# Eight-core hybrid decoder trunk: the DeltaNet mixer hands over after every instruction instead of after every stage

## The chip, the cores and the metric

The kernel runs on the eight cores of one Trainium2 chip. Each core works on one prompt of 2048 tokens (with 64 padded leading positions, 16 of them meta tokens) and on 16 short decode sequences of 4 tokens. The cores share no data and run the same program. The metric is the device time of the slowest core in microseconds (us).

## The reference

Two layers. In each, one input projection feeds four groups of heads. Group A is a gated DeltaNet with a short causal convolution; B, C and D are gated linear recurrences (HGRN2, GLA, RetNet). Their outputs are normalised per head, gated, projected, and a SwiGLU block follows. The parts that matter here, cut down:

```python
def _gla_chunk(s, inp):          # B, C, D, over 64 tokens
    q, k, v, g = inp
    b = jnp.cumsum(g, axis=1)
    att = jnp.einsum('bthk,bshk,btshk->bhts', q, k, dec)
    o = einsum(q * exp(b), s) + einsum(att, v)
    s_new = exp(b_last)[..., None] * s + einsum(k * exp(b_last - b), v)

def _delta_chunk(s, inp):        # A, over 64 tokens
    kk, qk = einsum(k, k), einsum(q, k)
    a_mat = where(strict, beta * dec * kk, 0.0)
    rhs = beta * (v - gam * einsum(k, s))
    u = triangular_solve(a_mat + eye(c), rhs)
    o = gam * einsum(q, s) + einsum(dec * qk, u)
    s_new = exp(b_last) * s + einsum(k * exp(b_last - b), u)
```

Before `_delta_chunk`, q, k and v of A go through the width-4 convolution and SiLU, and q and k are normalised to length one.

## The kernel before, in words

**Units.** The tokens of a core are cut into nine tiles: eight of 256 tokens, and a ninth with the last 64 prompt tokens and the 64 decode tokens. For each tile (`ti`) both layers (`l`) are done in turn, so there are 18 units of work. They follow each other strictly, since the states of all recurrences are carried from tile to tile and the second layer reads the first. A unit is: input projection, the four mixers, output projection, layer norm, the SwiGLU block, layer norm.

**What sets the order.** Nothing schedules this program. Every operation is issued where it stands in the Python code, into the in-order queue of its engine, by a `Tracker` that adds a semaphore wait where an operand was written or is still read by another instruction. All matmuls are line 135, all transposes line 139; activations are line 152, tensor-tensor line 155, tensor-scalar lines 164 and 165, scalar-tensor-tensor line 171, copies lines 175 and 176. One instruction that waits holds up all that stands behind it on its engine.

**The mixers as two generators.** `gen_A` issues DeltaNet, `gen_G` issues B, then C, then D, then the head norm of all three. A loop calls them in turn, one `next()` each, until both are used up:

```python
_gens = [gen_A(), gen_G()]
while _gens:
    for g_ in list(_gens):
        try:
            next(g_)
        except StopIteration:
            _gens.remove(g_)
```

What a generator issues between two `yield`s stands together in the queues; then the other one has its turn. `gen_A` has 72 yields in a unit of 256 tokens, `gen_G` has 63. In the two units of the ninth tile they are 54 and 51.

**The stages of A.** (1) Convolution of six 128-row blocks on VectorE (`cb` to `cs`, tiles `sb_fm`), four taps each, then SiLU on ScalarE. (2) Length normalisation of q and k, four blocks: square, a matmul with the block-ones matrix (`sb_fm,sb_c`), add, logarithm, exponential, product. (3) Gates: a matmul on `ba8`, then a chain of small operations on `s4g` and `s4q` (4 partitions). (4) For each of the two head pairs: masked copies, a transposing matmul of v (`sb_c,sb_bdt`, 64 columns), one block of small and full matmuls for each of four chunks (`sb_rowx`, `sb_ebl`, `sb_kTbd`, `sb_bdq`; here "row block"), masks on VectorE, and the inverse of the triangular matrix by five doublings (`sb_bdt` with `sb_bdt`: 56 matmuls in 14 groups of four). (5) For each of four chunks and two pairs, a chain of five matmuls with evacuations between them (`sb_kTbd`, `sb_TT`, `sb_att`, `sb_bdq`, `sb_kp`). Every float32 matmul is two entries in the profile, so a group of four is x8.

**The stages of G,** for each of B, C, D: for each head pair the decay sum (a scan and two subtractions on VectorE), three exponentials, six masked products (`sb_bdqG`, `sb_bdt`), score matmuls and transposes, a mask (`sb_attG`); then for each pair the state matmuls (`sb_kpG`), four state updates in a row (`sb_Sch`), eight output matmuls (`sb_attG` and `sb_bdqG`) and a copy to `o_allG`. Last comes the head norm: reduces and products on VectorE, then six slots of two masked copies, one matmul group and one product into `oT`.

After the loop, the head norm of A runs alone, and the output projection needs all of `oT`.

Of the kernel before, what the change touches and what calls it, by code (L numbers as in the profile page):

```python
# [321 lines left out]
def build_program(nlayers=NL, dbg=None):  # L322
# [59 lines left out]
    with st:  # L382
# [205 lines left out]
        for ti in range(NTILES):  # L588
# [36 lines left out]
            for l in range(nlayers):  # L625
# [198 lines left out]
                def gen_A():  # L824
                    for j in range(6):
# [5 lines left out]
                        T.ts(acc[:, 0:nreg], cb[j][:, 0:nreg], wtap(0), ALU.mult, eng="dve")  # L831
                        for tap in range(1, 4):
                            T.stt(acc[:, 0:nreg], cb[j][:, tap:tap + nreg], wtap(tap), acc[:, 0:nreg],
                                  ALU.mult, ALU.add, eng="dve")
                        if has_s:
                            av = acc[:, 64:128].rearrange("p (s t) -> p s t", t=4)
                            T.ts(av, cbs[j][:, :, 0:4], wtap(0), ALU.mult, eng="dve")
                            for tap in range(1, 4):
                                T.stt(av, cbs[j][:, :, tap:tap + 4], wtap(tap), av, ALU.mult, ALU.add, eng="dve")
                        T.act(cs[j][:, 0:nt], acc[:, 0:nt], AF.Silu)  # L840
                        yield
                        if has_s:
                            cst = tmpD()
                            T.copy(cst[:, 0:3], cb[j][:, nreg:nreg + 3], eng="dve")
                            T.copy(cst[:, 3:51].rearrange("p (s j) -> p s j", j=3), cbs[j][:, :, 4:7], eng="dve")
                            bt_ = bank("big")
                            T.transpose(bt_[0:51, 0:128], cst[:, 0:51], ident)
                            T.copy(cstage[0:51, j * 128:(j + 1) * 128], bt_[0:51, 0:128], eng="act")
                            if j == 5:
                                T.dma(convp_d[l], cstage[0:3, 0:768])  # L850
                                T.dma(convs_d[l].rearrange("s j f -> (s j) f"), cstage[3:51, 0:768])
                        else:
                            T.copy(hist[l][:, j, :], cb[j][:, nreg:nreg + 3], eng="dve")
                    for j in range(4):
# [367 lines left out]
```

How the kernel before makes its waits and increments, by code:

```python
    def _wait(self, e, tok):  # L55
        sem, val, src = tok
        k = (e, sem.name)
        if self.seen.get(k, 0) >= val:
            return
        self.seen[k] = val
        self.eng[e].wait_ge(sem, val)
        self.n_wait += 1
# [28 lines left out]
    def op(self, e, fn, reads, writes):  # L91
        rk, prk = [], []
        wk = [self._key(x) for x in writes]
        for x in reads:
            k = self._key(x)
            if k in wk:
                continue
            (prk if k[0].startswith("ps") else rk).append(k)
        self._deps(e, rk, wk, prk)
        ins = fn(self.eng[e])
        self.cnt[e] += 1
        ins.then_inc(self.sem[e], 1)
        self._commit((self.sem[e], self.cnt[e], e), rk + prk, wk)
        self.n_ins += 1
        return ins
# [1 line left out]
    def dma(self, out, in_, q="sp", **kw):  # L107
        ok = self._key(out)
        ik = self._key(in_)
        oap = out[0] if isinstance(out, tuple) else out
        iap = in_[0] if isinstance(in_, tuple) else in_
        i = self.dnext[q]
        self.dnext[q] = (i + 1) % N_DMA_SEMS
        sem = self.dsem[q][i]
        if self.dcnt[q][i] > 0:
            self._wait(q, (sem, self.dcnt[q][i], None))
        self._deps(q, [ik], [ok])
        ins = self.eng[q].dma_start(out=oap, in_=iap, **kw)
        self.dcnt[q][i] += 16
        ins.then_inc(sem, 16)
        self._commit((sem, self.dcnt[q][i], None), [ik], [ok])
        self.n_ins += 1
        return ins
```

## Time and profile before

| | us |
|---|---|
| median of two timed runs | 8544.46 (8526.81 and 8562.11) |
| the profiled execution | 8516.42 |
| its span, slowest core (core 6) | 8515.3 |
| spans of the eight cores | 8452.2 to 8515.3 |
| granted TensorE clock, mean of core 6 | 0.668 |
| busy over the span: TensorE, VectorE, ScalarE | 5547.4, 2979.4, 1858.0 |
| the chain that ended last: TensorE, VectorE, ScalarE, transfers, issue | 57%, 17%, 8%, 8%, 8% |

The profile is of one execution. Busy time on an engine is time in which it works on an instruction; PEclk is the TensorE clock that was granted, where 0.50 is the lower level (1.2 GHz) and 1.00 the upper (2.4 GHz). A number in square brackets at the end of a timeline row is the time for which the engine had been idle, and what released it.

### The profile page before, as it was taken

What the parts mean: (1) busy time and instruction counts of PE and PEld (TensorE: products, weight loads), DVE (VectorE), ACT (ScalarE), POOL (GpSimd) and SP (SyncE); (2) the same over time, 40 slices, a digit from 0 to 9 for tenths busy, and PEclk for the clock granted to TensorE, in tenths of its full rate; (3) what the DMA queues carried; (4) which work ended last, traced back from release to release, by engine and by line L of the source; (5) the groups of instructions that cost most, each with busy time, mean ns of one, the idle gap of its engine ahead of it and who ended that gap; (6) DMA issues with size and microseconds to landing.
All of it is one profiled execution on the core that took longest, in us unless ns stands there. A gap on an engine that the chain in (4) does not pass through costs nothing.

```text
span 8515.3 us, 109013 instructions; the slowest of 8 cores (8452.2 to 8515.3 us)
## 1 busy us (share of the span) xinstructions
PE 5547.4 (65%) x31440; PEld 4580.2 (54%) x31440; DVE 2979.4 (35%) x7529; ACT 1858.0 (22%) x4248; POOL 105.0 (1%) x120
## 2 busy tenths in 40 slices
PE   4757667675767676775767676667767575765554
PEld 3646556564656565654656465656556364643433
DVE  2414233333324243333333242424233333334243
ACT  2112121212121221213121212222121313121111
POOL 1110000000000000000000000000000000000000
PEclk7676666666676767676676667666666667665656
DMA  9991212112030302121120303031212203031413
GB/s 137 108 171 28 88 51 67 63 50 91 9 122 1 118 23 91 39 82 59 35 95 26 115 1 124 6 102 39 91 39 74 67 11 120 11 118 29 135 26 107
DMA packets 351701, 589.31 MB, mean 69 GB/s; under 512 B 128546, under 2 KB 212918, under 8 KB 351116
## 3 DMA queue, kind: packets, MB, share of 16 engines
q1 hardware_dynamic: 218188, 527.70, 19.5%
q0 software_dynamic: 132928, 54.63, 7.5%
q8 instruction: 266, 4.36, 0.2%
q14 instruction: 319, 2.61, 0.1%
HBM read 620.12 MB, written 71.39 MB: 81 GB/s over the span
## 4 chain that ended last, share of the span: by engine, by line
PE 57%; DVE 17%; ACT 8%; DMA 8%; issue 8%; DVEq 1%; ACTq 0%; SPq 0%
PE ps L135 55%; DMA sb_slab<-wslab 6%; DVE sb_fm L155 4%; DVE sb_bdt L164 2%; ACT sb_fm L152 2%; PE ps L139 1%; ACT L152 1%; DVE sb_fm L171 1%; ACT sb_bdt L152 1%; ACT sb_xT L152 1%; DMA sb_o_allG<-xp 1%; ACT sb_x1T L152 1%; DVE sb_bdt L155 1%; DVEq L61 1%; DVE sb_fm L186 1%
## 5 line engine op out<-in xcount | busy, mean ns | idle before, releaser
L135 PE MATMUL ps<-sb_x1Tb,sb_slab 128*128 128x256 bf16 (+1 forms) x6336 | 818.7, 299 | 385.9 <-ACT sb_x1Tb L152 291.5
L135 PEld LDWEIGHTS ps<-sb_x1Tb,sb_slab 128*128 128x128 bf16 x6336 | 653.6, 109 | 552.8 <-issue 428.1
L135 PE MATMUL ps<-sb_c,sb_bdt 128*128 128x64 f32 x2176 | 475.4, 390 | 727.4 <-DVE sb_bdt L164 548.0
L135 PEld LDWEIGHTS ps<-sb_c,sb_bdt 128*128 128x128 f32 x2176 | 433.1, 295 | 807.8 <-issue 807.8
L135 PE MATMUL ps<-sb_xTb,sb_slab 128*128 128x256 bf16 (+3 forms) x4608 | 687.7, 320 | 246.2 <-ACT sb_xTb L152 201.5
L135 PEld LDWEIGHTS ps<-sb_xTb,sb_slab 128*128 128x128 bf16 (+1 forms) x4608 | 516.8, 119 | 397.6 <-issue 277.5
L135 PE MATMUL ps<-sb_bdt 128*128 128x128 f32 x3808 | 570.6, 311 | 61.7 <-ACT sb_bdt L175 53.3
L135 PEld LDWEIGHTS ps<-sb_bdt 128*128 128x128 f32 x3808 | 531.7, 222 | 97.2 <-issue 93.1
L135 PE MATMUL ps<-sb_fm,sb_c 128*128 128x256 f32 (+1 forms) x1008 | 307.1, 445 | 356.8 <-DVE sb_fm L155 218.2
L175 ACT COPY sb_bdt<-ps 128x512 f32<-128x512 f32 (+1 forms) x405 | 218.2, 539 | 1271.8 <-PE ps L135 1245.0
L135 PE MATMUL ps<-sb_fm,sb_slab 128*128 128x256 bf16 (+1 forms) x3168 | 401.1, 293 | 68.1 <-DMA sb_slab<-wslab 63.5
L155 DVE TENSOR_TENSOR sb_fm<-ps,sb_fm 128x256 bf16<-128x256 f32 (+1 forms) x396 | 162.4, 410 | 784.7 <-PE ps L135 778.4
L135 PEld LDWEIGHTS ps<-sb_fm,sb_c 128*128 128x128 f32 x1008 | 204.1, 224 | 427.5 <-issue 405.9
L152 ACT ACTIVATE sb_fm<-ps 128x256 f32<-128x256 f32 (+1 forms) x666 | 242.1, 372 | 857.1 <-PE ps L135 835.2
L135 PEld LDWEIGHTS ps<-sb_fm,sb_slab 128*128 128x128 bf16 x3168 | 320.0, 107 | 146.2 <-issue 89.2
L152 ACT ACT_TABLE_LOAD x217 | 278.4, 1283 | 286.2 <-PE ps L135 137.4
L135 PE MATMUL ps<-sb_c,sb_rowx 4*128 4x1 f32 (+1 forms) x1088 | 267.6, 355 | 89.6 <-DVE sb_rowx L155 89.6
L135 PEld LDWEIGHTS ps<-sb_c,sb_rowx 4*128 4x128 f32 x1088 | 252.0, 316 | 106.0 <-issue 100.3
L152 ACT ACTIVATE sb_fm<-sb_fm 128x256 f32<-128x256 f32 (+1 forms) x576 | 213.5, 400 | 414.2 <-DVE sb_fm L164 112.9
L175 ACT COPY sb_sm<-ps 128x64 f32<-128x64 f32 x272 | 57.8, 212 | 957.8 <-PE ps L135 926.6
L155 DVE TENSOR_TENSOR sb_bdt<-ps,sb_bdt 128x512 f32<-128x512 f32 (+2 forms) x225 | 137.3, 610 | 357.4 <-PE ps L135 356.5
L135 PE MATMUL ps<-sb_bdqG,sb_bdt 128*128 128x128 f32 x816 | 145.6, 334 | 114.2 <-DVE sb_bdt L171 114.2
(234 smaller groups left out, 8144.4 us busy)
## 6 DMA issues: line engine op xcount, KB each, us to landing
sb_slab<-wslab SPq DMA_DIRECT2D x720, 512.0 KB, 4.3
sb_slab<-wslab SPq DMA_DIRECT2D x288, 352.0 KB, 3.9
wslab<-w_in POOLq DMA_DIRECT2D x28, 512.0 KB, 60.5
wslab<-w_g POOLq DMA_DIRECT2D x22, 512.0 KB, 103.0
wslab<-w_u POOLq DMA_DIRECT2D x22, 512.0 KB, 104.1
wslab<-w_d POOLq DMA_DIRECT2D x32, 352.0 KB, 54.2
sb_o_allG<-xp SPq DMA_DIRECT2D x15, 512.0 KB, 3.7
y_p<-sb_o_allG SPq DMA_DIRECT2D x15, 512.0 KB, 2.6
```

Source lines behind the costliest of these rows:

```text
L61: self.eng[e].wait_ge(sem, val)
L135: return self.op("pe", lambda e: e.matmul(out, lhsT, rhs, start=start, stop=stop), [lhsT, rhs], [out])
L139: return self.op("pe", lambda e: e.transpose(out, in_, ident), [in_, ident], [out])
L152: return self.op("act", lambda e: e.activation(out, in_, func, **kw), rd, [out])
L155: return self.op(eng, lambda e: e.tensor_tensor(out, in0, in1, op), [in0, in1], [out])
L164: return self.op(eng, lambda e: e.tensor_scalar(out, in0, s1, None, op0), rd, [out])
L171: return self.op("dve", lambda e: e.scalar_tensor_tensor(out, in0, scalar, in1, op0, op1), rd, [out])
L175: return self.op(eng, lambda e: e.copy(out, in_), [in_], [out])
L186: return self.op("dve", lambda e: e.reciprocal(out, in_), [in_], [out])
```

## The change

`gen_A` gets a `yield` after nearly each single instruction. No instruction is added, taken away or altered, and neither are `gen_G`, the loop that calls the two, or any buffer. Sections that a helper issues (the decay sum of the gates, the sample-state helpers) stay in one piece. Counted from the code, `gen_A` now has 443 yields in a unit of 256 tokens (before 72) and 341 in the units of the ninth tile (before 54). `gen_G` keeps its 63 and 51. The diff, cut to its pattern:

```diff
                         T.ts(acc[:, 0:nreg], cb[j][:, 0:nreg], wtap(0), ALU.mult, eng="dve")
+                        yield
                         for tap in range(1, 4):
                             T.stt(acc[:, 0:nreg], cb[j][:, tap:tap + nreg], wtap(tap), acc[:, 0:nreg],
                                   ALU.mult, ALU.add, eng="dve")
+                            yield
...
                         sq = tmpD()
                         T.tt(sq[:, 0:nt], cs[j][:, 0:nt], cs[j][:, 0:nt], ALU.mult, eng="dve")
+                        yield
                         b = bank("big")
                         T.matmul(b[:, 0:nt], C("bones"), sq[:, 0:nt])
                         yield
                         T.ts(sq[:, 0:nt], b[:, 0:nt], NORM_EPS, ALU.add)
+                        yield
                         T.act(sq[:, 0:nt], sq[:, 0:nt], AF.Ln)
+                        yield
...
                             for c in range(nch):
                                 T.matmul(Q1[:, c * 128:(c + 1) * 128], MT[:, c, :], Mm[:, c, :])
+                                yield
                             if j < 5:
                                 for c in range(nch):
                                     T.matmul(Q2[:, c * 128:(c + 1) * 128], Mm[:, c, :], MT[:, c, :])
+                                    yield
...
                             T.matmul(BD[:, 64:128], TT[pr][:, c, :], tr[:, 0:64])
+                            yield
                             u = next_sm()
                             T.copy(u[:, 0:64], BD[:, 64:128], eng="act")
                             yield
```

How the instructions stand now is best seen in three places of the first unit. The first is on TensorE, where A's normalisation and gates lead into its first row block. Before, from the second state matmuls of mixer B on:

```order
L135 MATMUL ps<-sb_vpB,sb_kpG 128x64 x4
L135 MATMUL ps<-sb_fm,sb_c 128x256
L135 MATMUL ps<-sb_ba,sb_c 4x256
L135 MATMUL ps<-sb_c,sb_bdt 128x64 x4
L135 MATMUL ps<-sb_c,sb_rowx 128x1 x3
```

The same place of A in the changed kernel:

```order
L135 MATMUL ps<-sb_vpD,sb_attG 128x64
L135 MATMUL ps<-sb_Sch,sb_bdqG 128x64
L135 MATMUL ps<-sb_fm,sb_c 128x256
L135 MATMUL ps<-sb_c,sb_bdt 128x64 x12
L135 MATMUL ps<-sb_ba,sb_c 4x256
L135 MATMUL ps<-sb_c,sb_bdt 128x64 x16
L135 MATMUL ps<-sb_c,sb_rowx 128x1 x3
```

The gates' matmul (`sb_ba`) stood in mixer B, and now it stands behind all of B, C and D, in the middle of G's head norm: 24 of the 28 matmuls around it are the head norm's six slots, and the last four are A's own. From the row block on, no matmul of G is left.

The second place is on TensorE too, at the doublings of A's first head pair. Before:

```order
L139 MATMUL ps<-sb_c,sb_bdt 128x128 x4
L135 MATMUL ps<-sb_bdt 128x128 x24
L135 MATMUL ps<-sb_bdqG,sb_bdt 128x128 x4
L139 MATMUL ps<-sb_c,sb_bdt 128x128 x4
L135 MATMUL ps<-sb_bdt 128x128 x24
L135 MATMUL ps<-sb_bdqG,sb_bdt 128x128 x4
```

In the changed kernel:

```order
L135 MATMUL ps<-sb_rowx,sb_c 128x128
L139 MATMUL ps<-sb_c,sb_bdt 128x128 x4
L135 MATMUL ps<-sb_bdt 128x128 x56
L139 MATMUL ps<-sb_c,sb_kTbd 128x128 x4
L135 MATMUL ps<-sb_c,sb_bdt 128x64 x4
```

Score matmuls of G stood between the doublings; now the 56 stand in one row.

The third place is on VectorE, around G's first state updates (`sb_Sch`). Before, they stood behind all of A's convolution, which was issued in blocks of four taps, as here around the masked products of G:

```order
L176 COPY sb_hist<-sb_fm 128x3
L164 TENSOR_SCALAR sb_fm<-sb_fm,sb_pp 128x256
L171 SCALAR_TENSOR_TENSOR sb_fm<-sb_fm,sb_pp 128x256 x3
L171 SCALAR_TENSOR_TENSOR sb_bdqG<-sb_fm,sb_c 128x4x64
L171 SCALAR_TENSOR_TENSOR sb_bdt<-sb_fm,sb_c 128x4x64 x2
```

In the changed kernel:

```order
L155 TENSOR_TENSOR sb_attG<-ps,sb_c 128x512
L171 SCALAR_TENSOR_TENSOR sb_fm<-sb_fm,sb_pp 128x256
L171 SCALAR_TENSOR_TENSOR sb_Sch<-sb_Sp0B,sb_eblc,ps 128x64
L171 SCALAR_TENSOR_TENSOR sb_fm<-sb_fm,sb_pp 128x256
L171 SCALAR_TENSOR_TENSOR sb_Sch<-sb_Sch,sb_eblc,ps 128x64 x2
L176 COPY sb_hist<-sb_fm 128x3
L171 SCALAR_TENSOR_TENSOR sb_Sch<-sb_Sch,sb_eblc,ps 128x64
```

The taps (`sb_fm<-sb_fm,sb_pp`) stand one by one between G's operations and reach on through mixers B and C.

## Rows read from the trace of the kernel before

**Rows 1.** One tile, `sb_nstatA`: count, ns least/median/most, first and last start.

```profile
L799 DVE TENSOR_REDUCE sb_nstatA<-sb_bdt x18: 421/686/686, 383.6 to 8394.5; 128x8 f32<-128x512 f32 x16, 128x4 f32<-128x256 f32 x2
```

**Rows 2.** Timeline, VectorE: first convolution and first head-norm reduce of one unit.

```profile
3956.80 0.34 DVE L164 TENSOR_SCALAR sb_fm<-sb_fm,sb_pp 128x256 f32<-128x256 f32 x1
...
4187.32 0.69 DVE L799 TENSOR_REDUCE sb_nstatA<-sb_bdt 128x8 f32<-128x512 f32 x1
```

**Rows 3.** Windows of that unit: stretch, length, busy by engine, PEclk, DMA.

```profile
3957.00:4006.00 49.00, 14.86 (x66) 11.10 (x66) 30.90 (x80) 20.18 (x42) 0.00 (x0) 0.60 0.06 21
4006.00:4039.00 33.00, 30.57 (x124) 27.33 (x124) 9.19 (x20) 2.60 (x7) 0.00 (x0) 0.50 0.00 1
4039.00:4061.00 22.00, 21.21 (x156) 20.45 (x156) 10.07 (x22) 9.19 (x21) 0.00 (x0) 0.87 0.00 1
4138.00:4174.00 36.00, 17.17 (x71) 15.60 (x70) 16.95 (x42) 1.42 (x7) 0.00 (x0) 0.50 0.00 1
4197.00:4390.00 193.00, 128.62 (x946) 103.31 (x944) 52.09 (x126) 51.06 (x103) 0.00 (x0) 0.85 0.42 137
```

**Rows 4.** Timeline: decay sum, exponentials, products, scores of one head pair (G).

```profile
3972.20 0.06 DVE L179 MEMSET sb_fm<- 128x1 f32 x1
...
3973.84 1.28 ACT L152 ACT_TABLE_LOAD   x1 [1.08 <-DVE sb_fm L155]
...
3978.14 0.87 DVE L171 SCALAR_TENSOR_TENSOR sb_bdt<-sb_fm,sb_c 128x256 f32<-128x256 f32 x2
...
3984.28 1.91 PE L135 MATMUL ps<-sb_bdqG,sb_bdt 128*128 128x128 f32 x8
```

**Rows 5.** Timeline: output matmuls (first, last), state matmuls, state updates (G).

```profile
4012.87 0.69 PE L135 MATMUL ps<-sb_vpB,sb_attG 128*128 128x64 f32 x2
...
4015.91 0.63 PE L135 MATMUL ps<-sb_Sch,sb_bdqG 128*128 128x64 f32 x2
...
4021.20 1.97 PE L135 MATMUL ps<-sb_vpB,sb_kpG 128*128 128x64 f32 x8
...
4127.16 0.66 DVE L171 SCALAR_TENSOR_TENSOR sb_Sch<-sb_Sch,sb_eblc,ps 128x64 f32<-128x64 f32 x2
```

**Rows 6.** Timeline, VectorE: head norm of G, its start and two output slots.

```profile
4138.21 0.68 DVE L790 TENSOR_REDUCE sb_nstatG<-sb_o_allG 128x8 f32<-128x512 f32 x1
...
4157.58 0.81 DVE L164 TENSOR_SCALAR sb_bdt<-sb_o_allG,sb_c 128x256 f32<-128x256 f32 x2
...
4160.98 0.81 DVE L164 TENSOR_SCALAR sb_bdt<-sb_o_allG,sb_c 128x256 f32<-128x256 f32 x2
```

**Rows 7.** Timeline: gates of A to its first matmul, then two row blocks.

```profile
3998.55 0.34 DVE L164 TENSOR_SCALAR sb_s4g<-sb_s4g,sb_nA 4x256 f32<-4x256 f32 x1 [0.61 <-ACT sb_s4g L152]
...
4006.27 1.94 PE L135 MATMUL ps<-sb_c,sb_bdt 128*128 128x64 f32 x8 [9.75 <-ACT sb_bdt L152]
...
4024.69 1.41 PE L135 MATMUL ps<-sb_c,sb_rowx 4*128 4x1 f32 x6 [1.52 <-DVE sb_rowx L155]
...
4029.26 1.27 PE L135 MATMUL ps<-sb_c,sb_rowx 4*128 4x1 f32 x6
```

**Rows 8.** Timeline, TensorE: last row block, transposes, doublings of A.

```profile
4033.11 0.79 PE L135 MATMUL ps<-sb_rowx,sb_c 4*128 4x128 f32 x2
...
4037.30 1.06 PE L139 MATMUL ps<-sb_c,sb_bdt 128*128 128x128 f32 x4
...
4039.18 7.43 PE L135 MATMUL ps<-sb_bdt 128*128 128x128 f32 x40 [0.82 <-ACT sb_bdt L175]
...
4109.23 3.19 PE L135 MATMUL ps<-sb_bdt 128*128 128x128 f32 x24 [1.49 <-ACT sb_bdt L175]
```

**Rows 9.** Timeline, TensorE: same matmul of A in two chunk steps.

```profile
4177.77 0.66 PE L135 MATMUL ps<-sb_sm,sb_TT 128*128 128x64 f32 x2 [0.90 <-DVE sb_sm L164]
...
4182.56 0.66 PE L135 MATMUL ps<-sb_sm,sb_TT 128*128 128x64 f32 x2 [0.90 <-DVE sb_sm L164]
```

**Rows 10.** Timeline, VectorE, unit 17: sample state of A after its load.

```profile
7914.08 0.69 DVE L155 TENSOR_TENSOR sb_vexp<-ps,sb_c 128x512 f32<-128x512 f32 x1 [10.57 <-PE ps L135]
```

More of the change, by code:

```diff
@@ L860, in gen_A @@
                         T.ts(sq[:, 0:nt], b[:, 0:nt], NORM_EPS, ALU.add)
+                        yield
                         T.act(sq[:, 0:nt], sq[:, 0:nt], AF.Ln)
+                        yield
                         T.act(sq[:, 0:nt], sq[:, 0:nt], AF.Exp, scale=-0.5)
+                        yield
                         if j < 2:
                             T.stt(cs[j][:, 0:nt], cs[j][:, 0:nt], 0.125, sq[:, 0:nt], ALU.mult, ALU.mult, eng="dve")
+                            yield
                         else:
                             T.tt(cs[j][:, 0:nt], cs[j][:, 0:nt], sq[:, 0:nt], ALU.mult, eng="dve")
+                            yield
                     r4 = slice(0, 4)
@@ L869, in gen_A @@
                     T.matmul(b[0:4, 0:nt], c8[:, 0:4], ba8[:, 0:nt])
+                    yield
                     T.act(s4g[:, 0:nt], b[0:4, 0:nt], AF.Exp, bias=pp4[:, 2 + l:3 + l])
+                    yield
                     T.ts(s4g[:, 0:nt], s4g[:, 0:nt], 1.0, ALU.add)
+                    yield
                     T.act(s4g[:, 0:nt], s4g[:, 0:nt], AF.Ln)
+                    yield
                     T.ts(s4g[:, 0:nt], s4g[:, 0:nt], nA[:, l:l + 1], ALU.mult)
+                    yield
                     T.act(s4q[:, 2, 0:nt], ba8[0:4, 0:nt], AF.Exp, scale=-1.0)
+                    yield
                     T.ts(s4q[:, 2, 0:nt], s4q[:, 2, 0:nt], 1.0, ALU.add)
+                    yield
                     T.recip(s4q[:, 2, 0:nt], s4q[:, 2, 0:nt])
+                    yield
                     bT4 = s4q[:, 0, :]
@@ L908, in gen_A @@
                             T.matmul(P5[:, c * 8 + 0:c * 8 + 1], Betax, ones4)
+                            yield
                             T.matmul(P5[:, c * 8 + 1:c * 8 + 2], Gamx, ones4)
+                            yield
                             T.matmul(P5[:, c * 8 + 2:c * 8 + 3], Wx, ones4)
+                            yield
                             if kind == "r":
                                 T.matmul(P5[:, c * 8 + 3:c * 8 + 4], hsel(pr), ebl4[:, c:c + 1])
+                                yield
                             else:
                                 T.matmul(P5[:, c * 8 + 3:c * 8 + 4], hsel(pr), ebl4[:, 4:5])
+                                yield
                                 T.matmul(P5[:, 64:80], hsel(pr), ebl4[:, 4:20])
+                                yield
                             T.matmul(P1[:, cc], hsel(pr), Bx, start=True, stop=False)
+                            yield
                             T.matmul(P1[:, cc], NBx, hsel(pr), start=False, stop=True)
+                            yield
                             T.matmul(P2[:, cc], kbd[:, c, :], kbd[:, c, :])
+                            yield
                             T.matmul(P3[:, cc], kbd[:, c, :], qbd[:, c, :])
+                            yield
                             T.matmul(P4[:, cc], onesrow, Betax)
```

43 lines of the change are left out of this document (added).

## The prediction

> **What bounds the kernel now.** I read the windows first, since the chain of waits only says that TensorE ends it (57%), not why. The mixers take 4187.32 + 0.69 − 3956.80 = 231.2 us of a unit [rows 2], and the stretch up to the end of the mixers is passed 18 times [rows 1]. The output projection and the SwiGLU block (4197 to 4390) have no generator in them, and the change does not touch them [rows 3]. So the whole effect lies in 18 mixer stretches. The windows show two kinds of stretch. In the first 49 us TensorE is busy for 14.86 us: VectorE and ScalarE prepare exponents and taps for both generators. In 4006 to 4061 it is busy for 51.8 of 55 us: row blocks and doublings of A fill it, with matmuls of G put where A would wait. Then comes G's head norm, 36.0 us with TensorE under half busy [rows 3]. The unit is thus bound by latency where one generator is alone and by TensorE where two overlap, and what counts is how much of A and G stand side by side.
>
> **What the change does to that.** The loop takes turns by yields. Before it was 72 against 63, so both ended almost together. Now it is 443 against 63: G is used up when A has done its first 63 instructions. Those are the convolution (6 × 6 = 36), the normalisation (4 × 6 = 24) and three gate instructions. Everything of A that loads TensorE comes after G has ended. Finer turns therefore mean less overlap, and the unit becomes G with A's convolution beside it, then A by itself. I price the two parts, each as the chain that ends last.
>
> **Part 1, G with the taps.** At the lower clock, since TensorE is sparse here as in the first window (0.60, of which the start still carries the projection's higher clock) [rows 3].
> - One head pair: from the start of the decay sum to the end of the six products 3978.14 + 0.87 − 3972.20 = 6.8 us, with a table load in it; then the score group 1.91 us and a mask of 0.7 us with 0.2 us of hand-over [rows 4]: 9.6 us. Two pairs and the second one's transposes (1.0): 20.
> - State and output of one pair: state group 1.97 us; four dependent updates at 0.66/2 + 0.06 = 0.39 us, 1.6 us; two taps between them at about 0.4 us each; the eight output matmuls take 4015.91 + 0.63 − 4012.87 = 3.7 us, of which 1.3 us need no updated state and run beside the updates [rows 5]. That is 1.97 + 1.6 + 0.8 + 2.4 = 6.7, so 13 for two, less 2 us in which the next mixer's decay sum starts beside the last outputs.
> - Mixer B: 20 + 13 − 2 = 31. Mixer C has one decay sum instead of two (−3.2), twice the state matmuls (+3.8), and its exponentials wait for a copy of B's output on ScalarE (+1): 33. Mixer D builds its decay first (2 × 0.7) and has A's normalisation beside it (two matmuls in its way, 1.2 us each, and some products): 37.
> - Head norm: 4138 to 4148, less two operations of A, 9.7 us, then six slots of 4160.98 − 4157.58 = 3.40 us and one of A's between: 31 [rows 6].
>
> Sum 31 + 33 + 37 + 31 = 132 us. The taps cost 13 us of VectorE in all; I put about half of them on the chain, the rest hides under waits for TensorE.
>
> **Part 2, A alone.**
> - Gates: from the scaling of `s4g` to the first matmul 4006.27 − 3998.55 = 7.7 us; nothing covers it now [rows 7].
> - Pair 0: v transposing 1.94; four row blocks of 4029.26 − 4024.69 = 4.57 us, 18.3; from the last row block's end (4033.11 + 0.79) to the first doubling 4039.18 − 4033.90 = 5.3, in which output matmuls of G stood before; the 14 groups: five take 7.43 us with the clock rising among them, the other nine 3.19/3 = 1.06 us each, 9.5, and 0.8 us of one evacuation in the last step: 17.7 [rows 7, 8]. Sum 43.2.
> - Pair 1: the same with 3.9 us of hand-over in place of 1.94, and two row blocks at the upper clock (−4.5), because the doublings end earlier than before: 40.7.
> - Chunks: eight steps of 4182.56 − 4177.77 = 4.79 us, which is A alone already, less 1 us for the first at the upper clock: 37.3 [rows 9]. To the end of the reduce 1.9.
>
> Sum 7.7 + 43.2 + 40.7 + 37.3 + 1.9 = 131 us.
>
> **A unit** then takes 132 + 131 = 263 us in place of 231.2: +32. Sixteen units: +512. In the two units of the ninth tile G ends after 51 instructions of A, inside the convolution (78 instructions there), so still more of A stands behind it: the last two blocks' taps, the normalisation, two pairs with half the row blocks. What covered A's work there was G's waiting for a sample state that is written out before the next is read, a wait of 10.57 us each time, as A's own last one still shows [rows 10]. I take +60 each, with +20 (only the two waits of one mixer are lost) and +90 (all of about 90 us of A's prepared work is laid bare) as ends. Total 512 + 120 = +632 us. The waits that the `Tracker` adds differ by 1483 more in the whole program, 82 a unit over four queues; most stand before instructions that wait anyhow, and I price them at nothing, with 5 us a unit as the upper end.
>
> The profiled execution lasted 8516.42 us, its span 8515.3; the median of the timed runs is 28 us above. 8544 + 632 = 9176, so about 9180.
>
> **The clock, and the skill.** In 4006 to 4039 TensorE is busy for 30.57 of 33.00 us and is granted 0.50 all the time; in 4039 to 4061, with the doublings, it gets 0.87 [rows 3]. The Trainium skill, TensorE: Matmul & The Clock Gate, Part 1, says that the clock is low by default and that continued activity releases it. By that rule alone A's long row of matmuls would run at the upper clock from its row blocks on; the trace disagrees for just those row blocks.
>
> **Table loads.** Order on ScalarE after the change: SiLU of the six blocks stands among G's exponentials of B and C, which makes about eight switches in the mixers in place of five. A load takes 1.28 us and the next activation starts right behind it [rows 4]; three more are 3.8 us on an engine that is mostly idle, and those in front of exponentials are within the 6.8 us above. The Trainium skill, ScalarE: Activation LUTs, What ACT_TABLE_LOAD costs, gives 2.66 us a switch with a drain; by it the sum would be some 4 us a unit higher.
>
> **Rivals.**
> - *The clock repays it (not slower).* G no longer breaks up A's matmuls, and from A's first row block to the last chunk TensorE stays at the upper clock. Row blocks at half: 2 × 18.3/2 less the 4.5 counted, −14; the doublings' first part −5; v transposing and hand-over −2; chunk steps, where the matmuls are about half of the 4.79 us, −9. Some −30 a unit: 263 − 30 = 233, nearly as before; with +20 each for the last two, 8544 + 32 + 40 = 8620. It decides if the row blocks run above 0.75. For it: one dense stretch of 85 us. Against: the dense stretch of [rows 3] stayed at 0.50. Chance 0.06. The page's rule of the paragraph above points this way.
> - *G alone is shorter than I counted.* Taps all hidden, D's extra work hidden, mixers overlapping more: 116 in place of 132, +16 a unit, +40 for each of the last two: 8544 + 256 + 80 = 8880. Chance 0.17.
> - *Worse.* The clock stays low in the doublings (14 × 1.9 in place of 17.7, +9 a pair), all taps on the chain (+6), added waits (+5): +61 a unit, +90 for the last two: 8544 + 976 + 180 = 9700. Chance 0.12.
> - *It doesn't do what it says.* If the scheduler or compiler reordered the queues, nothing would change: 8544. The order of instructions shown above follows the yields exactly; 0.01.
>
> My forecast has the rest, 0.64.
>
> **Range and chances.** A measurement of this kernel tells about 2%, 171 us. The range reaches from just below the short-G case, 8850, to just below the worst, 9650; each unit's +19 to +60 and the ends of the last two lie within it. Slower by over 2%: the forecast, both slower rivals, and part of the clock case, 0.93. Within 2%: 0.05. Faster by over 2% needs that A and G hindered each other more than they covered, for which no row speaks: 0.02.
>
> **What would show it.** In the profile after: mixer stretches of about 263 us; in a unit no instruction on `sb_rowx` until the fifth or sixth `sb_oT` product of G; TensorE nearly idle for 7.7 us ahead of A's first row block; G's last `oT` product about 132 us after the first tap; 4.79 us chunk steps throughout; the stretches between the mixers unchanged at 193 us and more. The prediction is wrong if row blocks stand at a high clock, if G's part ends well before 120 us or after 145 us, or if the SwiGLU stretches change.

## The result, and the profile after

The changed kernel takes 8922.06 us (median of 11 runs, 8906.88 to 8993.82), the kernel before 8506.33 us in the same comparison (10 runs, 8465.41 to 8578.39). The ratio is 1.0502, 95% interval 1.0467 to 1.0537: the change makes the kernel 5% slower, by 416 us. The forecast was 9180 us, from a unit of 263 us for A and G together.

First the page of the changed kernel's profile, its slowest core (5): the span, TensorE's busy time and the granted clock in 40 slices.

```profile
span 8921.0 us, 110568 instructions; the slowest of 8 cores (8866.9 to 8921.0 us)
...
PE 5577.5 (63%) x31440; PEld 4600.7 (52%) x31440; DVE 2970.8 (33%) x7529; ACT 1956.7 (22%) x4320; POOL 104.6 (1%) x120
...
PEclk7665667667575757576676758575757667675657
```

TensorE's busy time grew by only 30 us (from 5547.4), the span by 406: the time is idle time. The mean granted clock of the core shown is 0.671, and 0.668 in the profile before, so a lower clock over the whole span is not the cause. Next, one mixer stretch, in the views of [rows 1] and [rows 2]: the tile `sb_nstatA`, and the timeline of VectorE at the first operation of a stretch, at G's head norm (its first reduce, and two slots of output), and at the last reduce of A.

```profile
L799 DVE TENSOR_REDUCE sb_nstatA<-sb_bdt x18: 420/686/689, 409.7 to 8799.4; 128x8 f32<-128x512 f32 x16, 128x4 f32<-128x256 f32 x2
```

```profile
4133.27 0.34 DVE L164 TENSOR_SCALAR sb_fm<-sb_fm,sb_pp 128x256 f32<-128x256 f32 x1
...
4227.13 0.69 DVE L790 TENSOR_REDUCE sb_nstatG<-sb_o_allG 128x8 f32<-128x512 f32 x1 [2.04 <-ACT sb_o_allG L175]
...
4247.59 0.80 DVE L164 TENSOR_SCALAR sb_bdt<-sb_o_allG,sb_c 128x256 f32<-128x256 f32 x2
...
4250.99 0.80 DVE L164 TENSOR_SCALAR sb_bdt<-sb_o_allG,sb_c 128x256 f32<-128x256 f32 x2
...
4257.58 0.48 DVE L171 SCALAR_TENSOR_TENSOR sb_oT<-ps,sb_pp,sb_fm 128x256 bf16<-128x256 f32 x1 [2.19 <-PE ps L135]
4257.98 0.33 DVE L164 TENSOR_SCALAR sb_s4g<-sb_s4g,sb_nA 4x256 f32<-4x256 f32 x1
...
4390.02 0.69 DVE L799 TENSOR_REDUCE sb_nstatA<-sb_bdt 128x8 f32<-128x512 f32 x1
```

The stretch is 4390.02 + 0.69 − 4133.27 = 257.4 us where [rows 2] had 231.2. It falls into two parts, as forecast. G's last product into `oT` ends at 4258.06, 124.8 us in. A's gates are being scaled from 4257.98 on, and all the rest is A alone, 132.6 us. The slots of the head norm keep the 3.40 us of [rows 6].

Over all units: the mean of the sixteen full stretches is 256.5 us (before 231.9), the two of the ninth tile take 323.9 and 323.2 (before 292.4 and 291.3). The 18 together grow from 4294.2 to 4751.3 us, +457. What lies outside them went from 4221.1 to 4169.7, −51: the two profiles are of different cores and executions. The eight cores of the one profile before have 4141 to 4221 us there, and kernels that differ in the mixers alone showed 4134.8 to 4235.7. The change does not reach that part.

Windows of the same unit, with the columns of [rows 3]: mixers B and D, the head norm, A's first row blocks, the doublings, the chunk steps, and the stretch with the SwiGLU block.

```profile
4134.00:4167.00 33.00, 19.74 (x88) 17.43 (x88) 16.03 (x46) 11.31 (x21) 0.00 (x0) 0.55 0.07 25
...
4196.00:4227.00 31.00, 20.14 (x90) 17.93 (x89) 16.32 (x46) 8.19 (x20) 0.00 (x0) 0.56 0.00 1
4227.00:4258.00 31.00, 13.11 (x52) 10.77 (x50) 15.18 (x34) 2.38 (x8) 0.00 (x0) 0.50 0.00 0
4266.50:4289.50 23.00, 19.74 (x81) 17.56 (x81) 6.35 (x10) 1.17 (x3) 0.00 (x0) 0.50 0.00 1
4289.50:4306.50 17.00, 15.30 (x107) 14.26 (x105) 2.79 (x5) 5.55 (x10) 0.00 (x0) 0.82 0.00 1
...
4352.00:4390.00 38.00, 21.74 (x78) 18.03 (x78) 7.92 (x32) 3.39 (x16) 0.00 (x0) 0.52 0.00 0
4400.00:4593.00 193.00, 129.79 (x948) 104.21 (x947) 52.61 (x129) 50.90 (x103) 0.00 (x0) 0.85 0.43 138
```

In [rows 3] the 55 us from 4006 on had TensorE at 94%. Now mixers B and D have it at 60 and 65%, the head norm at 42%, the chunk steps at 57%. These are gaps that the other generator used to fill. The last row answers to the last of [rows 3]: nearly the same.

TensorE's timeline where A begins to be alone: the gates' wait, the first row block and the start of the next two, the transposes, the doublings, and the first matmuls of the second pair.

```profile
4265.64 1.94 PE L135 MATMUL ps<-sb_c,sb_bdt 128*128 128x64 f32 x8 [8.17 <-ACT sb_bdt L152]
4267.51 1.44 PE L135 MATMUL ps<-sb_c,sb_rowx 4*128 4x1 f32 x6
...
4272.10 1.27 PE L135 MATMUL ps<-sb_c,sb_rowx 4*128 4x1 f32 x6
...
4276.54 1.27 PE L135 MATMUL ps<-sb_c,sb_rowx 4*128 4x1 f32 x6
...
4288.87 1.08 PE L139 MATMUL ps<-sb_c,sb_bdt 128*128 128x128 f32 x4 [3.26 <-DVE sb_bdt L171]
4290.77 7.00 PE L135 MATMUL ps<-sb_bdt 128*128 128x128 f32 x40 [0.82 <-ACT sb_bdt L175]
4297.97 8.10 PE L135 MATMUL ps<-sb_bdt 128*128 128x128 f32 x64 [0.20 <-ACT sb_bdt L175]
4307.05 1.13 PE L135 MATMUL ps<-sb_bdt 128*128 128x128 f32 x8 [0.98 <-ACT sb_bdt L175]
...
4309.12 1.08 PE L135 MATMUL ps<-sb_c,sb_bdt 128*128 128x64 f32 x8 [0.51 <-DVE sb_TT L155]
```

TensorE waits for the gates for 8.17 us; a row block takes 4276.54 − 4272.10 = 4.44 us ([rows 7]: 4.57), the first pair's all at the lower clock; the 112 doubling entries take 4308.18 − 4290.77 = 17.4 us, for which the prediction had 17.7. The chunk steps, one matmul of each (compare [rows 9]):

```profile
4366.09 0.66 PE L135 MATMUL ps<-sb_sm,sb_TT 128*128 128x64 f32 x2 [0.90 <-DVE sb_sm L164]
4370.88 0.66 PE L135 MATMUL ps<-sb_sm,sb_TT 128*128 128x64 f32 x2 [0.90 <-DVE sb_sm L164]
```

Last, two groups of the page: G's score matmuls and the table loads.

```profile
L152 ACT ACT_TABLE_LOAD x289 | 370.8, 1283 | 541.9 <-DVE sb_fm L155 136.4
L135 PE MATMUL ps<-sb_bdqG,sb_bdt 128*128 128x128 f32 x816 | 205.1, 430 | 426.0 <-DVE sb_bdt L171 426.0
```

The score matmuls had waited 114.2 us for their masked products, at 334 ns each. In the changed kernel A has nothing to put into that wait, and it is 426.0 us. The mean rises to 430 ns: 784 of the 816 entries now take 400 ns or more, as at the lower clock, where before it were 288. The table loads rose from 217 to 289.

### The profile page after: what moved, and what is told of

It reads as the page before. It is cut to its first block, busy times and chain, and to the rows that moved or that the text cites. A ratio compares the mean times of both kernels' runs of the same rounds, so it can differ in the third digit from the quotient of the medians.

```text
span 8921.0 us, 110568 instructions; the slowest of 8 cores (8866.9 to 8921.0 us)
## 1 busy us (share of the span) xinstructions
PE 5577.5 (63%) x31440; PEld 4600.7 (52%) x31440; DVE 2970.8 (33%) x7529; ACT 1956.7 (22%) x4320; POOL 104.6 (1%) x120
## 4 chain that ended last, share of the span: by engine, by line
PE 53%; DVE 18%; issue 10%; DMA 9%; ACT 8%; DVEq 1%; ACTq 0%; SPq 0%
PE ps L135 51%; DMA sb_slab<-wslab 7%; DVE sb_fm L155 3%; DVE sb_bdt L164 2%; PE ps L139 2%; ACT L152 2%; ACT sb_bdt L152 1%; DVE sb_bdt L155 1%; DVE sb_bdt L171 1%; ACT sb_fm L152 1%; DMA sb_o_allG<-xp 1%; DVE sb_Sch L171 1%; ACT sb_xT L152 1%; ACT sb_x1T L152 1%; DVEq L61 1%
## 5 line engine op out<-in xcount | busy, mean ns | idle before, releaser
L135 PE MATMUL ps<-sb_x1Tb,sb_slab 128*128 128x256 bf16 (+1 forms) x6336 | 757.6, 283 | 411.4 <-ACT sb_x1Tb L152 293.3
L135 PEld LDWEIGHTS ps<-sb_x1Tb,sb_slab 128*128 128x128 bf16 x6336 | 615.4, 104 | 555.6 <-issue 463.9
L135 PE MATMUL ps<-sb_bdt 128*128 128x128 f32 x3808 | 542.1, 305 | 83.4 <-ACT sb_bdt L175 75.8
L135 PEld LDWEIGHTS ps<-sb_bdt 128*128 128x128 f32 x3808 | 510.7, 217 | 122.4 <-issue 120.2
L135 PE MATMUL ps<-sb_bdqG,sb_bdt 128*128 128x128 f32 x816 | 205.1, 430 | 426.0 <-DVE sb_bdt L171 426.0
L135 PE MATMUL ps<-sb_fm,sb_slab 128*128 128x256 bf16 (+1 forms) x3168 | 371.4, 277 | 90.1 <-DMA sb_slab<-wslab 79.3
L135 PEld LDWEIGHTS ps<-sb_bdqG,sb_bdt 128*128 128x128 f32 x816 | 179.8, 322 | 471.5 <-issue 471.5
L135 PEld LDWEIGHTS ps<-sb_fm,sb_slab 128*128 128x128 bf16 x3168 | 299.8, 101 | 159.3 <-issue 120.5
```

What stands on the lines that cost most here:

```text
L135: return self.op("pe", lambda e: e.matmul(out, lhsT, rhs, start=start, stop=stop), [lhsT, rhs], [out])
```

## The experiments

Theory: what sets a stretch is how much of one generator's waits is covered by the other's work, and the fine yields cost time only because the loop gives one turn each, so that G ends early. Rivals: fine switching costs by itself (single taps and single matmuls delay the other's chains, more waits, more table loads), or the clock does. The stretches below are measured as above in each kernel's profile. "G ends" and "first row block" count from the start of the stretch; all are means of the sixteen full units. In e2 and e3, where A's convolution comes later, a stretch starts with G's first decay sum. The kernel before was run beside each set: 8506 us beside the changed kernel and e1 to e4, 8484 beside e5 to e8, 8494 beside e9 to e11; each ratio is to those of its own set.

| kernel | median, us | ratio to before (95%) | stretch | G ends | first row block | ninth tile, last two |
|---|---|---|---|---|---|---|
| before | 8506 | | 231.9 | 217.6 | 52.2 | 292.4, 291.3 |
| changed | 8922 | 1.0502 (1.0467 to 1.0537) | 256.5 | 123.6 | 133.1 | 323.9, 323.2 |
| e1 | 8480 | 0.9976 (0.9900 to 1.0051) | 229.5 | 227.9 | 49.8 | 293.6, 294.4 |
| e2 | 9177 | 1.0771 (1.0700 to 1.0842) | 267.5 | 131.5 | 143.8 | 326.8, 328.0 |
| e3 | 9250 | one run | 277.1 | 113.8 | 153.6 | 329.5, 329.6 |
| e4 | 8158 | 0.9583 (0.9509 to 0.9656) | 210.4 | 208.8 | 48.4 | 292.8, 292.3 |
| e5 | 8826 | one run | 248.6 | 160.4 | 73.3 | 305.5, 305.4 |
| e6 | 8883 | one run | 258.0 | 256.6 | 47.7 | 307.5, 311.7 |
| e7 | 8094 | 0.9531 (0.9510 to 0.9553) | 210.0 | 208.4 | 48.3 | 275.3, 275.1 |
| e8 | 8384 | 0.9887 (0.9856 to 0.9917) | 228.9 | 187.0 | 57.1 | 270.8, 270.8 |
| e9 | 8304 | 0.9779 (0.9730 to 0.9829) | 221.0 | 219.6 | 52.1 | 292.1, 292.0 |
| e10 | 8329 | 0.9811 (0.9747 to 0.9876) | 222.5 | 220.3 | 53.6 | 292.5, 292.9 |
| e11 | 8422 | 0.9913 (0.9872 to 0.9953) | 226.5 | 223.0 | 53.1 | 292.7, 292.5 |

**e1: the changed kernel, seven turns of A for each of G.** All 443 fine yields stay; only the ratio of turns changes.

```diff
-_gens = [gen_A(), gen_G()]
+_gens = [(gen_A(), 7), (gen_G(), 1)]
...
-            next(g_)
+            for _turn in range(g_[1]):
+                next(g_[0])
```

> The changed kernel, with its yields after every instruction, but the loop gives the DeltaNet generator seven turns for each turn of the other (443/63 = 7.0; all work is done). Theory (balance: the time was lost because G was used up while A was still in its normalisation): the two end together again, a mixer stretch of 228 to 236 us in place of 256.5 and 231.2, total within 1% of the kernel before. Rival 1 (granularity itself costs, by more switches between the two streams, more table loads and 1483 more semaphore waits): the stretch stays above 245 us, total at least 3% over the kernel before.

Measured: 8480 us, no different from before, a stretch of 229.5 us, and 185 table loads. The whole loss is gone with the yields still in place. So it is neither the fine yields nor the single taps that cost 5%. It is the balance.

The added waits are not tested by this run, since they went too. The profile's page counts 109013 instructions before and 110568 after; the difference of 1555 is the prediction's 1483 waits and the 72 table loads. In e1 it is 108951. Kernels without one fine yield have as many (e2 110397, e3 110731), so they come with the lost overlap. No run separates them from it. Where A is alone they cost next to nothing: its first pair takes 43.5 us for the 43.2 worked out from rows of the kernel before, its chunk steps 4.79 us as before.

**e2: the kernel before, coarse, with most of A held back.** It has no fine yield at all, but A gets only ten stages during G, one after every six of G's.

```diff
+ga_, gg_ = gen_A(), gen_G()
+held, every = (4, 12) if has_s else (10, 6)
+na_ = 0
+for ng_, _ in enumerate(gg_):
+    if ng_ % every == every - 1 and na_ < held:
+        next(ga_)
+        na_ += 1
+for _ in ga_:
+    pass
```

> The kernel before, with its coarse yields, but A is held back: only its first ten stages (convolution and normalisation) are issued between the stages of G, one for each six of G's, and all the rest of A after G has ended (in the ninth tile four stages, one for each twelve; all work is done). Theory (balance): the slow order is made again without any fine yield, a mixer stretch of 252 to 262 us, total 4 to 6% over the kernel before. Rival 1 (granularity): as fast as the kernel before, within 1%.

Measured: 9177 us, ratio 1.077. The slow order makes the kernel slow without one fine yield, even slower than the change does, and above what I expected (252 to 262 us a stretch, 4 to 6% in all). Of the 11 us by which its stretch exceeds the changed kernel's, 8 are in G's part: it ends at 131.5 us in place of 123.6.

**e3: G entirely, then A.** The loop is replaced by two loops in a row, so nothing stands beside anything.

```diff
+for g_ in (gen_G(), gen_A()):
+    for _ in g_:
+        pass
```

> The kernel before, with G issued to its end and then all of A (all work is done). This gives G's length with nothing beside it and A's whole length. By my sums in the prediction G without taps and normalisation is 132 - 6.5 - 4.5 = 121 us; with the 124 us that were measured for G with them it should be 113 to 116 if they cost what I took for them, and 120 to 123 if they are nearly hidden. A alone is 131 to 134 us from its gates on, and 25 to 32 us ahead of it for convolution and normalisation. Mixer stretch 272 to 290 us, total 8 to 12% over the kernel before.

Measured: 277.1 us, of which G takes 113.8 and A 163.3. This gives each length alone, and so a measure for all the others: what a kernel saves against 277.1 is what it covers. The changed kernel covers 20.6 us, the kernel before 45.2, e4 66.7. It also splits the 256.5 us of the changed kernel: between G's end and A's first row block stood 39.8 us, now 9.5, so 30.3 us of convolution and normalisation are covered; and G is 9.8 us longer for it. In blocks of four taps, as in e2, the like costs G 17.7 us. The gates' wait is 9.75 us here. TensorE's timeline of e3, the gates' matmul and the next one:

```profile
4433.00 1.01 PE L135 MATMUL ps<-sb_ba,sb_c 8*4 8x256 f32 x2
4443.76 1.94 PE L135 MATMUL ps<-sb_c,sb_bdt 128*128 128x64 f32 x8 [9.75 <-ACT sb_bdt L152]
```

G's part takes 9.8 us more in the changed kernel than here, and table loads are in it. ScalarE and VectorE at the second pair of mixer B, first in the changed kernel, with A's SiLU between two loads, then in e3:

```profile
4146.68 0.69 DVE L182 TENSOR_TENSOR_SCAN sb_fm<-sb_fm 128x256 f32<-128x256 f32 x1
...
4147.31 1.28 ACT L152 ACT_TABLE_LOAD   x1
...
4149.03 1.28 ACT L152 ACT_TABLE_LOAD   x1
4150.33 1.03 ACT L152 ACTIVATE sb_fm<-sb_fm 128x256 f32<-128x256 f32 x3
```

```profile
4305.02 0.69 DVE L182 TENSOR_TENSOR_SCAN sb_fm<-sb_fm 128x256 f32<-128x256 f32 x1
...
4306.50 1.03 ACT L152 ACTIVATE sb_fm<-sb_fm 128x256 f32<-128x256 f32 x3 [0.88 <-DVE sb_fm L155]
```

From scan to exponentials it is 3.65 us in place of 1.48, and G's products wait for them.

In the ninth tile the serial order takes 329.5 us, so the kernel before covered only 37 us there.

**e5 and e6: three turns and twelve turns of A.** The edit is e1's with a 3 and a 12.

> The changed kernel, with three turns of A for each turn of G, so that G ends when A has issued 189 of its 443 instructions, inside the doublings of pair 0. Balance theory (what counts is how much of A's matmul work stands beside G): a point between one turn (256.5 us a mixer stretch) and seven turns (229.5). The first 63 instructions of A are its convolution and normalisation, which load TensorE little; the next 126 hold the row blocks and half the doublings of one pair, so more is covered than by a straight line in the count (247.5): about 240 us, the first row block at some 75 us of the stretch and G's end at 165. Total 8922 - 16 x 16.5 - 2 x 10 = 8640, 8560 to 8760. Rival (one turn each is slow because single taps and single matmuls delay each other, whatever the balance): the stretch stays near 256 and the total within 60 us of 8922.

> The changed kernel with twelve turns of A for each of G: A's 443 instructions are used up when G has done 37 of its 63 turns. Balance theory: now G is the one left over. It stands alone for its last 26 turns, of which the head norm is some 31 us and the rest of mixer D some 15, while A, with G's 37 turns beside it, needs about 215 us: 255 to 265 us a stretch, total 8850 to 9000, G's head norm starting after 220 us. Rival (finer turns of A are good by themselves, the more of A per turn the better): at or below the 229.5 us and 8480 us of seven turns.

Measured, three turns: 248.6 us, where I expected 240; the first row block at 73.3 us and G's end at 160.4, as expected (75 and 165). The sum explains the miss. After G's end at 160.4 stand 88 us of A alone: half a pair's doublings, the whole second pair (41 to 42 us, see the last section but two) and the chunk steps (39). I had not added that up. The total, 8826, where I expected 8560 to 8760, also has 4236 us outside the mixers, the highest of all kernels. Twelve turns: 258.0 us, 8883, as expected. Now it is G that is left over; A's last `sb_TT` matmul stands 64 us before the end. So of the ratios tried the one at which both end together has the shortest stretch, and too much of A in front costs as much as too little: 277.1 (none), 256.5 (1), 248.6 (3), 229.5 (7), 258.0 (12); three and twelve turns were run once each.

**e4: both recorded, merged one by one.** In the eight full tiles both generators of the kernel before are run to their ends with the `Tracker` only writing down their instructions; these are then issued in proportion, each list's share done being kept equal. So G is taken apart into single instructions as well.

```diff
+for g_ in (gen_A(), gen_G()):
+    T.rec = []
+    for _ in g_:
+        pass
+    lists_.append(T.rec)
+    T.rec = None
+keyed_ = [((i_ + 0.5) / len(ops_), w_, i_) for w_, ops_ in enumerate(lists_)
+          for i_ in range(len(ops_))]
+for _, w_, i_ in sorted(keyed_):
+    lists_[w_][i_]()
```

> The kernel before with both generators recorded as lists of instructions and merged instruction by instruction in proportion to their lengths (tiles of 256 tokens; the ninth tile as before; all work is done). Theory (balance): both streams end together, so the mixer stretch is at most that of the kernel before, 215 to 235 us, total 0 to 3% faster than before. Rival 1 (granularity): more waits and switches than in any other version, stretch above 240 us, total at least 2% slower.

Measured: 8158 us, ratio 0.958, a stretch of 210.4 us, better than the 215 to 235 us and 0 to 3% that I expected. Fine interleaving done on both sides and in balance is worth 4%, where the change, which does it on one side and out of balance, costs 5%. Whose grain brings it was open, since e4 differs from the kernel before in three things: A's grain, G's grain and the rule of turns.

**e9, e10 and e11: the same merge, with A, G, or both kept in their groups between yields.** A group is placed by its middle.

```diff
+for g_, kept_ in ((gen_A(), True), (gen_G(), False)):       # e9; e10: False, True; e11: True, True
+    T.rec, groups_ = [], []
+    for _ in g_:
+        if kept_:
+            groups_.append(T.rec)
+            T.rec = []
+    groups_.extend([T.rec] if kept_ else [[f_] for f_ in T.rec])
...
+            keyed_.append(((done_ + len(x_) / 2) / all_, w_, i_))
```

> The proportional merge of e4 (eight tiles), with G as single instructions and A in the 72 groups between its old yields. Asks whose fine grain is worth the 4%. Theory 1: in the two-instruction pairs of A (matmul group, then its evacuation) G's head norm and updates find their gaps only if G is single: most of the gain is G's, 215 us a stretch, ratio 0.965. Theory 2: it is A's matmul groups kept apart that let G's short ones through: this one stays near 228 us, ratio 0.99 to 1.00.

> The same merge with A as single instructions and G in the 63 groups between its yields, which is the changed kernel's grain at balance. Seven turns a turn gave 229.5 us and a ratio of 0.998. Theory 1 (the gain is G's grain): 228 us, 0.99 to 1.00. Theory 2 (the gain is A's grain, and seven turns lost it by a poor balance): 215 us or less, 0.97.

> The same merge with both in their groups: only the rule of taking turns differs from the kernel before (share of instructions issued in place of one group each). If the whole gain of e4 is the rule and not the grain: 210 to 215 us a stretch, ratio 0.96 to 0.97. If it is the grain: 225 to 235 us, ratio 0.99 to 1.01, as the kernel before.

Measured: both coarse 226.5 us, G fine 221.0, A fine 222.5, both fine 210.4. Neither of my two theories holds, since each had one side bring nearly all. The rule of turns alone gives 5.4 us against the kernel before (ratio 0.991). G's grain gives 5.5 and A's 4.0, and both together 16.1, more than the sum of 9.5. In the total times the excess (3.3% for both against 2.4% for the two singly, from e11) is not clear of the intervals.

The traces show where the gains lie. From A's first `sb_TT` matmul to its last it is 49.8 us with both coarse, 46.3 with A fine, 42.9 with G fine and 39.2 with both fine (means of the sixteen units). So at the chunk steps the two grains simply add up, 3.5 + 6.9 for 10.6. The excess lies before the first step, whose `sb_TT` matmul stands 170.0, 169.8, 171.4 and 165.0 us into the stretch, in the same order: there only both together gain anything. Why was not looked into.

The end of the stretch shows what grain does at the chunk steps. TensorE's timeline in e11, two rounds of one slot of G's head norm (`sb_c,sb_bdt` x8) and one chunk step of A:

```profile
4109.78 0.66 PE L143 MATMUL ps<-sb_sm,sb_TT 128*128 128x64 f32 x2 [0.90 <-DVE sb_sm L172]
...
4114.53 1.94 PE L143 MATMUL ps<-sb_c,sb_bdt 128*128 128x64 f32 x8 [1.45 <-DVE sb_bdt L172]
4116.26 0.64 PE L143 MATMUL ps<-sb_Sp0A,sb_kTbd 128*128 128x64 f32 x2
4117.79 0.66 PE L143 MATMUL ps<-sb_sm,sb_TT 128*128 128x64 f32 x2 [0.90 <-DVE sb_sm L172]
...
4125.97 0.66 PE L143 MATMUL ps<-sb_sm,sb_TT 128*128 128x64 f32 x2 [0.90 <-DVE sb_sm L172]
```

A round is 4125.97 − 4117.79 = 8.18 us, and that is the sum of a step alone, 4.79 [rows 9], and a slot alone, 3.40 [rows 6]: 8.19. Although A and G take turns here, the round is as long as if nothing of the one lay beside the other. VectorE's timeline of that round says why:

```profile
4116.57 0.48 DVE L179 SCALAR_TENSOR_TENSOR sb_oT<-ps,sb_pp,sb_fm 128x256 bf16<-128x256 f32 x1 [2.19 <-PE ps L143]
...
4121.37 0.28 DVE L179 SCALAR_TENSOR_TENSOR sb_o_allA<-ps,sb_colsb,sb_sm 128x64 f32<-128x64 f32 x1 [3.72 <-PE ps L143]
...
4121.76 0.81 DVE L172 TENSOR_SCALAR sb_bdt<-sb_o_allG,sb_c 128x256 f32<-128x256 f32 x2
```

It waits 2.19 us for G's matmuls with A's next product queued behind, then 3.72 us for A's with G's masked copies queued behind. A group holds a whole chain with its waits, and in an in-order queue the other's work can't enter it. The same place in e7, where all instructions stand singly:

```profile
3922.64 0.66 PE L153 MATMUL ps<-sb_sm,sb_TT 128*128 128x64 f32 x2
3923.75 0.66 PE L153 MATMUL ps<-sb_sm,sb_att 128*128 128x64 f32 x2 [0.45 <-ACT sb_sm L193]
3924.85 0.66 PE L153 MATMUL ps<-sb_Sp0A,sb_bdq 128*128 128x64 f32 x2 [0.45 <-ACT sb_sm L193]
3925.30 0.63 PE L153 MATMUL ps<-sb_sm,sb_kp 128*128 128x64 f32 x2
3925.73 1.06 PE L153 MATMUL ps<-sb_c,sb_bdt 128*128 128x64 f32 x4
3926.58 0.63 PE L153 MATMUL ps<-sb_Sp0A,sb_kTbd 128*128 128x64 f32 x2
3927.01 1.06 PE L153 MATMUL ps<-sb_c,sb_bdt 128*128 128x64 f32 x4
3928.12 0.66 PE L153 MATMUL ps<-sb_sm,sb_TT 128*128 128x64 f32 x2
```

A round is 3928.12 − 3922.64 = 5.48 us. G's slot is split, half of its matmuls stand in A's wait before `sb_TT`, and TensorE's waits of 1.45 and 0.90 us are gone. Rounds differ within a unit: after the first one they are 5.1 to 6.5 us here, 5.9 to 6.8 with only G fine (e9), 5.7 to 8.2 with only A fine (e10) and 6.1 to 8.5 in e11.

**e7: e4's merge in all nine tiles.** The steps for the sample states, which are written out and read back, are kept whole.

> Both generators merged instruction by instruction in proportion to their lengths, in all nine tiles, with the sample states' steps of the ninth tile kept whole. The merge of e4 took 210.4 us a stretch in the eight tiles and left the ninth at 292.5 us. Balance theory: in the ninth tile too the two sequences then end together, and single instructions fill each other's waits: 265 us each, -27 x 2, total 8158 - 55 = 8100, 8060 to 8150. Rival: the ninth tile is held by the writing and reading of the sample states, not by the order, and stays at 290: 8158.

Measured: 8094 us, ratio 0.953, 390 us less than the kernel before beside it (8484), the fastest of all. The ninth tile's stretches fall from 292.5 to 275 us; I had expected 265. TensorE is also busy for less in e7, 5358.9 us against 5547.4 with the same matmuls, at a mean granted clock of 0.701 (before 0.668). What part of the 390 us that is was not separated. But e1 has 5379.4 us, and it is no faster than the kernel before.

**e8: an order planned at build time.** Next comes the instruction whose engine would idle least by a table of costs, with a term that holds the two lists to the same share done:

```diff
+idle = start(x_) - free.get(x_[0][0], 0.0)
+lag = left[w_][pos[w_]] / tot[w_]
+c_.append((max(idle, 0.0) - PLAN_LAG * lag, w_))
```

> The two recorded sequences merged by a plan in place of the proportion: next comes the instruction whose engine would idle least before it by a table of costs made from the durations in these traces, with a term that holds the two sequences to the same share done. If what is left in the proportional merge are waits of one sequence with the other's instruction queued behind: 200 us a stretch, total 8000, 7900 to 8100. If the plan's costs (which know neither the clock nor the hand-overs well) misplace as much as they place: within 1% of 8158. If it lets one sequence run ahead: the uncovered rest comes back, 8250 to 8400.

Measured: 8384 us, 3.6% above e7: the third case of its expectation. The plan let G run ahead: G ends at 187.0 us, and 42 us of A alone follow. In the ninth tile its 270.8 us are the shortest of all, although there, too, one list is left over: A's last operation on a sample state ends 37 us before G does. Whether a plan that holds the balance would beat the plain proportion was not tried.

## Why the prediction was right, and where it was off

The mechanism was right: G is used up while A has done its convolution and normalisation, and A's row blocks, doublings and chunk steps then stand alone. e1 shows that the fine yields cost nothing once both end together, e2 that the lost balance makes the kernel slow without them. The time, 8922, is within the range but 258 us below the forecast. Against the profiled execution the forecast was +632 and the measurement 8921.0 − 8515.3 = +406. The 226 us between are 118 in the units, 57 in the ninth tile and 51 outside the mixers.

- **The unit, +32 forecast, +24.6 measured: 118 us over sixteen.** Part 1 was 132 us and measured 123.6 in the mean. In the unit shown, mixer B took 33.6 us from its decay sum on (forecast 31), C 29.1 (33), D 30.8 (37), the head norm 31.0 (31). B was too short by 3, C and D too long by 10. Without A's share (6.5 us for taps, some 4.6 of the 6 that D has over B for A's normalisation) my sum for G is about 121 us; e3 shows G alone at 113.8. So it is the chain of G itself that I made too long, by 7 us. The trace of e3 says where: in the same unit B takes 29.9 us, C 25.2, D 28.7 and the head norm 30.3. My terms less A's share are 29.4, 31.4, 30.8 and about 30. Nearly all of the miss is mixer C. From its decay sum to the end of its second mask it takes 13.2 us, for which the sum has 17.8 (20 − 3.2 + 1): I took a table load into the 6.8 us of every pair, and in e3 mixers B to D have one load in all, at B's first pair; C's exponentials wait for none. C's state part takes 12.0 us for 13.2.
- **What A's first part costs G.** 11 us in that sum, and 123.6 − 113.8 = 9.8 measured. The size is near, the terms are not. Between e3 and the changed kernel B and C grow by 4 us each and D by 2, where I had most of it in D. And the loads come with A's SiLU, so they belong here and not into G's own chain: 2.2 us of B's growth stand at two loads and the SiLU between them.
- **Part 2, 131 forecast, 132.9 measured.** Gates 7.7 forecast, and 4265.64 − 4257.98 = 7.7 measured; the first pair 43.2 forecast, and 4309.12 (start of the second pair) − 4265.64 = 43.5 measured; chunk steps 4.79 us as forecast. The first matmul of the chunk steps starts at 4350.37, so the second pair takes 41.3 us, for 40.7, and steps and reduce 40.3, for 39.2. Here the part that is alone came out within 2% of its sum from rows, and the one in which two chains run side by side within 7%.
- **The ninth tile, +60 a unit forecast, +31.6 and +31.9 measured: 57 us.** I took most of 90 us of A's work as hidden in the waits of the sample states. e3 shows that the kernel before covered only 37 us there in all, so even an order that covers nothing would lose no more than that. The upper bound was in no row of the trace before; a sum of both generators' own parts in that tile would have given it.
- **The rest of the program, no change forecast, −51 us measured.** This is the spread of cores and executions, see the first section.
- **The median that it starts from.** I measured from 8544, two runs. Ten more give 8506. The step of 28 us from profile to median made the forecast higher, and the changed kernel's median lies 1 us above its span.

Of the rivals, *the clock repays it* is refuted: the first pair's row blocks stay at 0.50 with nothing of G among them, as the window above shows, and the chunk steps are at 0.52. *G alone is shorter than I counted* had 8880 in all, nearer to the 8922 than my 9180. But that is luck for the most part. Its +16 a unit is further from +24.6 than my +32, and its condition failed, since the taps are not all hidden. The 51 us outside the mixers and the lower median of the kernel before, which it did not foresee, make up for it. *Worse* did not occur: the clock is up in the doublings (0.82 in that window), and the first pair and the chunk steps are as long as the rows before say, with all the added waits. That the change *doesn't do what it says* was wrong too.

The table loads rose by 72, for which I had forecast three a unit, 54. At 1.28 us each that is 92 us of ScalarE. They are not what makes the order slow: e3 has the fewest, 181, and is the slowest, and e2 is slow with 225. But in G's chain they are not free, as the timelines under e3 show, so some of the 9.8 us a unit is theirs. How much in all no run separates; e1, with 185, is without them.

## What to carry to other kernels

When two in-order instruction streams are merged by turns, first make both end together: count the turns of each, and weigh them, before asking how fine a turn should be. Then make both fine, not one (16.1 us against 5.5 or 4.0 here), since a coarse group on either side holds a whole chain of waits and the other side's work can't enter it; a round that takes the sum of both chains alone (here 8.18 = 4.79 + 3.40) is the sign. One run in serial order gives the two lengths alone, and with them what any other order covers; no order tried here took longer than it.

## What the runs showed of the hardware

**The clock.** From the changed kernel's profile, windows at a pair: row blocks, the doublings, and the next pair's row blocks.

```profile
4266.50:4284.00 17.50, 17.50 (x73) 15.81 (x73) 1.96 (x4) 0.54 (x2) 0.00 (x0) 0.50 0.00 1
...
4294.00:4296.00 2.00, 2.00 (x13) 2.00 (x13) 0.00 (x0) 0.58 (x1) 0.00 (x0) 0.60 0.00 0
4296.00:4298.00 2.00, 1.80 (x17) 1.64 (x16) 0.69 (x1) 0.67 (x2) 0.00 (x0) 1.00 0.00 0
...
4312.00:4314.00 2.00, 2.00 (x12) 1.59 (x11) 0.00 (x0) 0.00 (x0) 0.00 (x0) 0.66 0.03 8
4314.00:4316.00 2.00, 2.00 (x11) 2.00 (x10) 0.81 (x1) 0.00 (x0) 0.00 (x0) 0.50 0.00 0
```

By the means of these windows (an estimate) the clock rises to the upper level (2.4 GHz) at about 4295.6, in the 128 × 128 doublings, and falls back to 1.2 GHz at about 4312.6, early in the second pair's row blocks. Ahead of the fall, from 4308 to 4312, TensorE was busy for 2.42 of 4.00 us. In the first pair's v transposing and row blocks, from 4266.5 to 4284, it is busy for 17.50 of 17.50 us and the clock stays at 0.50. Why there and not in the doublings, no run here shows. The Trainium skill, TensorE: Matmul & The Clock Gate, Part 1, says that sustained matmul activity releases the clock; the trace agrees for the doublings (0.50 to 1.00) and disagrees for the row blocks (0.50 throughout).

**The blind merge.** I had not expected that two streams of waits on four engines, merged in blind proportion to their instruction counts, would beat the kernel before by 4.7%, and this one plan with costs, in the one setting tried, by 3.5% (8094 against 8384).
